# A hybrid decoder layer: the first unit of the up projection as eight plain block products, with its sums of x on VectorE

## The chip, the cores and the metric

The kernel runs as one program on the 8 cores of one Trainium2 chip (two dies of four cores). Each core computes its own share and none waits for another. The time is the device time of the slowest core, in microseconds. Engines are named as in the profile: PE is TensorE, DVE is VectorE, ACT is ScalarE, POOL is GpSimd, SP is SyncE, which only issues DMAs here.

## What is computed

One layer of a decoder trunk on a prompt of 1024 rows and on 64 sample rows, all in float32. What matters here is its first part, a gated feed-forward block in front of the attention:

```python
def swiglu(x, wi, wo):
    g, u = jnp.split(x @ wi, 2, axis=-1)
    return (jax.nn.silu(g) * u) @ wo
...
    x = layer_norm(DEEPNORM_ALPHA * x + 0.5 * swiglu(x, ffn_wi[0], ffn_wo[0]), ln_g[0], ln_b[0])
```

`x` is 1024 wide, `wi` is 1024 x 5632 (gate and up, 2816 columns each) and `wo` is 2816 x 1024. Attention, retention, the second feed-forward block and two more layer norms follow.

## The kernel before

Every core does the first feed-forward block for all 1024 rows of its input. The up projection is cut into 11 units (`UNITS`) of 256 gate columns and 256 up columns. A unit is a product of two by two blocks: weights wa11 and wa12 (gate, upper and lower 512 of the depth), wa21 and wa22 (up, the same), and x blocks b11 and b21 (left 512 rows of x, upper and lower depth), b12 and b22 (right 512 rows). Eight block products would do; the kernel does seven (`PRODS`) by the Strassen-Winograd scheme, from sums and differences of the blocks: ws1, ws2 of the weights, made anew in each unit, and x_s0 = b12 - b11, x_s1 = b22 - b12, x_s2 = b22 - x_s0, x_s3 = b21 - x_s2 of x, made once in unit 0 and used by all units.

Float32 products are made of three matmuls: each operand is split into a high part, which ACT copies out (`w_hi`, `x_hi`, into `u_hi` and `xc_hi`), and a low part, which DVE gets as the difference (`w_lo`, `x_lo`, into `u_lo` and `xc_lo`). `three` issues high by high, high by low and low by high. A block product is thus 2 tiles of 128 columns x 4 depth steps x 3 = 24 matmuls of 128x512. There are three slots for split weights, and x splits are made in two pieces (`PIECES`) of 128x1024.

The order on each engine is written out by hand, and semaphores hold it together: `u_dve` counts DVE's operations on weights, `xb_hi` and `xb_lo` the split x pieces, `xb_sum` and `xb_mid` the sums of x, `prod_done` the finished products. In unit 0 GpSimd makes x_s0, x_s1 and x_s3 (`x_sum`) and the last low part, DVE makes x_s2 between them. Products go to three pairs of PSUM banks (0, 2 and 4), from where ACT and DVE put the results together (`up_step`): s1 is product 0, g1 the gate of the left half, q_g2 an intermediate and then the gate of the right half, u1_h1 and u2_h2 the up parts and then the gated values, which GpSimd's queue stores to HBM (`spill_unit`). SP loads the first blocks in the order wa11, b11 (two pieces), wa12, b21, wa21, wa22, b12, b22, and then each unit's weights as their places come free.

The down projection follows, seven block products of 11 steps each, then the rest of the layer.

## Time and profile before

| | |
|---|---|
| time, median of 2 runs | 1133.52 us (1132.95 to 1134.09) |
| time of the profiled execution | 1132.34 us |
| its span, slowest core (core 4) | 1130.8 us; the cores from 1124.3 to 1130.8 |
| busy share of the span | PE 93%, PE weight load 79%, DVE 56%, ACT 28%, GpSimd 13% |
| chain that ended last, by engine | PE 76%, DVE 8%, DMA 8%, issue 4%, ACT 2% |

The span goes from a core's first instruction to its last one, and the time holds 1.5 us more. The profile page and the timelines are of core 4 unless a group says otherwise. A matmul's length in a row overlaps the next one's; their pace is read from the starts. Names in rows have no buffer numbers: `xc_lo<-x_s,xc_hi` is a low part of a sum of x.

### The profile page before, as it was taken

What the parts mean: (1) busy time and instruction counts of PE and PEld (TensorE: products, weight loads), DVE (VectorE), ACT (ScalarE), POOL (GpSimd) and SP (SyncE); (2) the same over time, 40 slices, a digit from 0 to 9 for tenths busy, and PEclk for the clock granted to TensorE, in tenths of its full rate; (3) what the DMA queues carried; (4) which work ended last, traced back from release to release, by engine and by line L of the source; (5) the groups of instructions that cost most, each with busy time, mean ns of one, the idle gap of its engine ahead of it and who ended that gap; (6) DMA issues with size and microseconds to landing.
All of it is one profiled execution on the core that took longest, in us unless ns stands there. A gap on an engine that the chain in (4) does not pass through costs nothing.

```text
span 1130.8 us, 15855 instructions; the slowest of 8 cores (1124.3 to 1130.8 us)
## 1 busy us (share of the span) xinstructions
PE 1051.1 (93%) x5647; PEld 894.7 (79%) x5647; DVE 628.2 (56%) x824; ACT 313.0 (28%) x497; POOL 149.0 (13%) x156
## 2 busy tenths in 40 slices
PE   4699999999999999997889989899999999899994
PEld 3578888888888888775667768777999799899994
DVE  5977566756675766556698788971015303420012
ACT  3422232222222222343334534341124410200000
POOL 2700000000000000000290420500100200100002
PEclk9799999999999999999999989999999999999997
DMA  7133332333333223897636533600546468778760
GB/s 225 42 100 112 112 122 84 111 104 108 94 98 120 103 66 109 231 245 201 204 100 175 153 102 98 201 1 1 174 150 211 143 217 254 227 261 266 255 242 22
DMA packets 72477, 165.13 MB, mean 146 GB/s; under 512 B 6620, under 2 KB 29356, under 8 KB 70988
## 3 DMA queue, kind: packets, MB, share of 16 engines
q1 hardware_dynamic: 65472, 135.88, 40.0%
q0 software_dynamic: 6784, 28.18, 6.9%
q8 instruction: 47, 0.77, 0.3%
q14 instruction: 30, 0.25, 0.1%
q10 hardware_dynamic: 144, 0.07, 0.0%
HBM read 141.60 MB, written 22.74 MB: 145 GB/s over the span
## 4 chain that ended last, share of the span: by engine, by line
PE 76%; DVE 8%; DMA 8%; issue 4%; ACT 2%; SPq 1%; POOL 1%; DVEq 0%; POOLq 0%; ACTq 0%
PE ps L1587 22%; PE ps L1404 16%; PE ps L1406 16%; PE ps L1405 16%; DMA b_raw<-in_ffn_wo 4%; DVE b_lo L1015 2%; PE ps L1409 2%; DVE h_lo L1014 1%; PE ps L1585 1%; DMA b<-in_x_cols 1%; PE ps L1523 1%; DMA h_raw<-h_spill 1%; DMA b_t<-in_ffn_wo 1%; DMA out_rs<-st 1%; DVE y L948 1%
## 5 line engine op out<-in xcount | busy, mean ns | idle before, releaser
L1404 PE MATMUL ps<-xc_hi,u_hi 128*128 128x512 f32 x616 | 242.9, 394 | 25.2 <-DVE xc_lo L979 21.6
L1405 PE MATMUL ps<-xc_lo,u_hi 128*128 128x512 f32 x616 | 242.1, 393 | 0.0
L1406 PE MATMUL ps<-xc_hi,u_lo 128*128 128x512 f32 x616 | 241.9, 393 | 0.0
L1404 PEld LDWEIGHTS ps<-xc_hi,u_hi 128*128 128x128 f32 x616 | 117.1, 190 | 51.4 <-issue 27.0
L1404 PE MATMUL ps<-b_hi,h_hi 128*128 128x512 f32 x308 | 124.5, 404 | 28.6 <-DVE b_lo L1015 28.4
L1406 PEld LDWEIGHTS ps<-xc_hi,u_lo 128*128 128x128 f32 x616 | 117.1, 190 | 24.5
L1405 PEld LDWEIGHTS ps<-xc_lo,u_hi 128*128 128x128 f32 x616 | 117.2, 190 | 24.3
L1406 PE MATMUL ps<-b_hi,h_lo 128*128 128x512 f32 x308 | 121.9, 396 | 0.0
L1405 PE MATMUL ps<-b_lo,h_hi 128*128 128x512 f32 x308 | 121.7, 395 | 0.0
L1587 PE MATMUL ps<-x,w_slot 128*128 128x144 f32 (+1 forms) x672 | 101.5, 293 | 0.0
L1404 PEld LDWEIGHTS ps<-b_hi,h_hi 128*128 128x128 f32 x308 | 58.7, 191 | 52.0 <-issue 40.5
L679 ACT ACTIVATE h_hi<-h_raw 128x512 fp32r<-128x512 f32 x77 | 48.6, 632 | 159.1 <-PE ps L1406 51.8
L1587 PEld LDWEIGHTS ps<-x,w_slot 128*128 128x128 f32 x672 | 89.5, 190 | 3.1 <-issue 1.6
L1587 PE MATMUL ps<-x2T,w_slot 128*128 128x144 f32 x704 | 88.1, 289 | 1.8 <-DVE hT L948 1.2
L1587 PEld LDWEIGHTS ps<-x2T,w_slot 128*128 128x128 f32 x704 | 87.8, 193 | 2.2 <-issue 2.2
L1014 DVE TENSOR_TENSOR h_lo<-h_raw,h_hi 128x512 fp32r<-128x512 f32 x77 | 67.3, 874 | 31.6 <-ACT b_hi L679 31.4
L679 ACT ACTIVATE u_hi<-wa 128x1024 fp32r<-128x1024 f32 x44 | 46.6, 1058 | 135.2 <-PE ps L1406 127.7
L984 DVE TENSOR_TENSOR u_lo<-wa,u_hi 128x1024 fp32r<-128x1024 f32 x44 | 54.7, 1244 | 46.1 <-ACT u_hi L679 46.1
L1406 PEld LDWEIGHTS ps<-b_hi,h_lo 128*128 128x128 f32 x308 | 58.8, 191 | 12.9
L679 ACT ACTIVATE u_hi<-ws 128x1024 fp32r<-128x1024 f32 x33 | 35.0, 1061 | 120.9 <-PE ps L1406 112.2
L1405 PEld LDWEIGHTS ps<-b_lo,h_hi 128*128 128x128 f32 x308 | 58.9, 191 | 11.4
L948 DVE SCALAR_TENSOR_TENSOR hT<-sg,ps 128x144 f32<-128x144 f32 x22 | 6.6, 303 | 75.8 <-PE ps L1587 67.9
(297 smaller groups left out, 1392.3 us busy)
## 6 DMA issues: line engine op xcount, KB each, us to landing
w_slot<-in_w_own SPq DMA_DIRECT2D x128, 512.0 KB, 4.7
wa<-in_ffn_wi SPq DMA_DIRECT2D x44, 512.0 KB, 4.1
h_raw<-h_spill SPq DMA_DIRECT2D x77, 256.0 KB, 3.7
h_spill<-tm POOLq DMA_DIRECT2D x11, 1024.0 KB, 5.5
b_raw<-in_ffn_wo SPq DMA_DIRECT2D x33, 256.0 KB, 5.0
h_spill<-u_h POOLq DMA_DIRECT2D x11, 512.0 KB, 3.3
b_t<-in_ffn_wo SPq DMA_DIRECT2D x22, 256.0 KB, 4.8
b<-in_x_cols SPq DMA_DIRECT2D x8, 512.0 KB, 12.1
```

Source lines behind the costliest of these rows:

```text
L679: ins = nc.scalar.activation(dst, src, ACT.Copy)
L948: return nc.vector.scalar_tensor_tensor(out=out, in0=in0, scalar=scalar, in1=in1, op0=op0, op1=op1)
L984: tt(u_lo[s][:], w_src[i][:], fr(u_hi[s][:]), ALU.subtract).then_inc(u_dve, 1)
L1014: tt(h_lo[s][:], h_raw[s][:], fr(h_hi[s][:]), ALU.subtract)
L1015: tt(b_lo[s][:], step_source(q, k, s), fr(b_hi[s][:]), ALU.subtract).then_inc(d_lo_ready, 1)
L1404: mm(out, a_hi, b_hi, start=first, stop=False)
L1405: mm(out, a_hi, b_lo, start=False, stop=False)
L1406: return mm(out, a_lo, b_hi, start=False, stop=last)
L1409: return nc.tensor.transpose(out, src, ident[0:rows, 0:rows])
L1523: ins = mm(bank(G_BANKS[d % 3]), y[:, t * D + d * P:t * D + (d + 1) * P], k_aged[t][:], start=t == 0, stop=t == PREV)
L1585: mm(bank(rot_bank(j), n=P), kxT[k][:, h * DK:(h + 1) * DK], w_slot[u % SLOTS][:, place * P:(place + 1) * P], start=k == 0, stop=k == dept ...
L1587: ins = mm(bank(n % 3, n=width), w_slot[u % SLOTS][:, place * P:(place + 1) * P], rhs[:, k * pitch + col:k * pitch + col + width], start=k ...
```

## The change

The first unit no longer uses the seven products. It is done as eight plain block products (`FIRST`: weight block, x block, PSUM bank), two of them summed in each of the four bank pairs 0, 2, 4 and 6, so that they use all eight banks. The four weight blocks get splits of their own, the fourth in places that s1 and u2_h2 have later (`e_hi`, `e_lo`). The gate halves go through Silu straight from banks 0 and 4, and the up halves are multiplied in from banks 2 and 6. Units 1 to 10 stay as they were, but their counts of semaphores are shifted.

The four sums of x are made on DVE, behind the splits that the first unit needs; GpSimd makes none, and its small constant loads wait for the last x block. b12 gets its split in the place of x_s3's (`x_split`), and x_s3 is made in place of b21. The splits of the sums and unit 1's first weights are queued on ACT and DVE behind waits for finished products. wa11 comes in two halves, with the first piece of b11 between them. ACT begins with a Silu of two elements, which brings the load of its table to the head of its queue.

```diff
-SUM_OF = {3: 1, 4: 0, 5: 2, 6: 1}
+FIRST = ((0, 0, 0), (1, 1, 0), (2, 0, 2), (3, 1, 2), (0, 7, 4), (1, 6, 4), (2, 7, 6), (3, 6, 6))
+FIRST_LO_AT = (2, 3, 4, 5)
+SPLIT_ORDER = (0, 1, 7, 6, 2, 3, 4, 5)
+SUM_ORDER = (4, 2, 3, 5)
...
-        b11, b21, x_s2 = [at(n, q * K, 4 * HALF) for n, q in (("b11", 38), ("b21", 46), ("x_s2", 30))]
-        b12 = at("b12", (92 + 16 * 6) * K, 4 * HALF)
-        b22, x_s0, x_s1, x_s3 = [at(n, (100 + 16 * i) * K, 4 * HALF) for n, i in (("b22", 6), ("x_s0", 4), ("x_s1", 3), ("x_s3", 5))]
-        x_block = (b11, b21, x_s2, x_s1, x_s0, x_s3, b22)
+        b11, b21 = at("b11", 38 * K, 4 * HALF), at("b21_s3", 46 * K, 4 * HALF)
+        b12, b22 = [at(n, (92 + 16 * i) * K, 4 * HALF) for n, i in (("b12", 4), ("b22", 3))]
+        x_s0, x_s1, x_s2 = [at(n, (100 + 16 * i) * K, 4 * HALF) for n, i in (("x_s0", 4), ("x_s1", 3), ("x_s2", 2))]
+        x_block = (b11, b21, x_s2, x_s1, x_s0, b21, b22, b12)
+        e_hi, e_lo = at("e_hi", 34 * K, D, FR), at("e_lo", 2 * K, D, FR)
...
-            def load_a(g, b):
-
-                if g:
+            def load_a(g, b, half=None):
+
+                if g > 1:
                     sp.wait_ge(u_dve, weight_op(g - 1, (5, 10, 7, 9)[b]))
+                elif g:
+                    sp.wait_ge(u_dve, FIRST_LO_AT[b])
                 wi = w["ffn_wi1"].rearrange("(k p) n -> p k n", p=P)
-                k0 = 4 * (b % 2)
+                k0, nk = 4 * (b % 2) + (2 if half else 0), 4 if half is None else 2
                 c0 = (b // 2) * DFF + g * 2 * P
-                dst = (wa11, wa12, wa21, wa22)[b]
-                sp.dma_start(dst[:].rearrange("p (k n) -> p k n", k=4), wi[:, k0:k0 + 4, c0:c0 + 2 * P]).then_inc(a_loaded[b], 16)
+                dst = first_src[b][:].rearrange("p (k n) -> p k n", k=4)[:, k0 % 4:k0 % 4 + nk, :]
+                sp.dma_start(dst, wi[:, k0:k0 + nk, c0:c0 + 2 * P]).then_inc(a_first if half == 0 else a_loaded[b], 16)
...
-            load_a(0, 0)
-            load_block(0, b11)
+            load_a(0, 0, 0)
+            load_block(0, b11, (0,))
+            load_a(0, 0, 1)
+            load_block(0, b11, (1,))
             load_a(0, 1)
             load_block(1, b21)
             load_a(0, 2)
...
-            x_sum(x_s0, b12, b11, landed(2), landed(0))
-            x_sum(x_s1, b22, b12, landed(3), landed(2))
-            x_sum(x_s3, b21, x_s2, landed(1), lambda p: pool.wait_ge(xb_mid, p + 1))
+            for p in range(PIECES):
+                pool.wait_ge(x_in[3][p], 16)
...
-            last = PRODS - 1
-            for p in range(PIECES):
-                pool.wait_ge(xb_hi, PIECES * last + p + 1)
-                nc.gpsimd.tensor_tensor(piece(xc_lo[last], p), piece(b22, p), fr(piece(xc_hi[last], p)), ALU.subtract).then_inc(xb_last, 1)
...
+            def x_hi_piece(x, p):
+                if x in (0, 1, 7, 6):
+                    act.wait_ge(x_in[{0: 0, 1: 1, 7: 2, 6: 3}[x]][p], 16)
+                elif x == 2:
+                    act.wait_ge(xb_sum, sum_count(2, p))
+                elif x == 5:
+                    act.wait_ge(xb_sum, sum_count(5, p))
+                    act.wait_ge(prod_done, 7)
+                else:
+                    act.wait_ge(xb_sum, sum_count(3, PIECES - 1))
+                copy(piece(x_split(x)[0], p), piece(x_block[x], p), xb_hi)
+
+            def first_hi(a, half=None):
+                cols = slice(0, D) if half is None else slice(half * 512, (half + 1) * 512)
+                act.wait_ge(a_first if half == 0 else a_loaded[a], 16)
+                copy(first_split[a][0][:, cols], first_src[a][:, cols], u_hi_ready)
...
+            act.wait_ge(half_set, 1)
+            nc.scalar.activation(st6[:, 0:2], neg_half[:], ACT.Silu)
+            for p in range(2):
+                first_hi(0, p)
+                x_hi_piece(0, p)
+            first_hi(1)
+            x_hi(1)
+            first_hi(2)
+            first_hi(3)
+            x_hi(7)
+            x_hi(6)
+            act.wait_ge(prod_done, 2)
+            nc.scalar.activation(g1[:], two_banks(0), ACT.Silu).then_inc(g1_ready, 1)
             x_hi(2)
-            for g in range(UNITS):
+            w_hi(1, 0)
+            x_hi(3)
+            w_hi(1, 1)
+            x_hi(4)
+            act.wait_ge(prod_done, 6)
+            nc.scalar.activation(q_g2[:], two_banks(4), ACT.Silu).then_inc(g2_ready, 1)
+            w_hi(1, 2)
+            x_hi(5)
...
-            def x_lo(i):
+            def x_lo(x):
                 for p in range(PIECES):
-                    dve.wait_ge(xb_hi, PIECES * i + p + 1)
-                    tt(piece(xc_lo[i], p), piece(x_block[i], p), fr(piece(xc_hi[i], p)), ALU.subtract).then_inc(xb_lo, 1)
+                    x_lo_piece(x, p)
+
+            def x_lo_piece(x, p):
+                hi, lo = x_split(x)
+                dve.wait_ge(xb_hi, split_count(x, p))
+                if x == 2:
+                    dve.wait_ge(xb_sum, sum_count(5, PIECES - 1))
+                tt(piece(lo, p), piece(x_block[x], p), fr(piece(hi, p)), ALU.subtract).then_inc(xb_lo, 1)
+
+            def x_sum(x, out, a, b):
+                for p in range(PIECES):
+                    if x == 4:
+                        dve.wait_ge(x_in[2][p], 16)
+                        dve.wait_ge(x_in[0][p], 16)
+                    elif x == 2:
+                        dve.wait_ge(x_in[3][p], 16)
+                        dve.wait_ge(xb_sum, sum_count(4, p))
+                    elif x == 5:
+                        dve.wait_ge(xb_hi, split_count(1, p))
+                        dve.wait_ge(xb_sum, sum_count(2, p))
+                    tt(piece(out, p), piece(a, p), piece(b, p), ALU.subtract).then_inc(xb_sum, 1)
+
+            def first_lo(a, half=None):
+                cols = slice(0, D) if half is None else slice(half * 512, (half + 1) * 512)
+                dve.wait_ge(u_hi_ready, 1 + half if a == 0 else 2 + a)
+                hi, lo = first_split[a]
+                tt(lo[:, cols], first_src[a][:, cols], fr(hi[:, cols]), ALU.subtract).then_inc(u_dve, 1)
...
             def h2_of(u):
                 dve.wait_ge(g2_ready, u + 1)
-                dve.wait_ge(u2_ready, u + 1)
-                stt(u2_h2[:], q_g2[:], 0.5, u2_h2[:], ALU.mult, ALU.mult).then_inc(h2_ready, 1)
+                if u:
+                    dve.wait_ge(u2_ready, u)
+                else:
+                    dve.wait_ge(prod_done, len(FIRST))
+                stt(u2_h2[:], q_g2[:], 0.5, u2_h2[:] if u else two_banks(6), ALU.mult, ALU.mult).then_inc(h2_ready, 1)
...
+            for p in range(2):
+                first_lo(0, p)
+                x_lo_piece(0, p)
+            first_lo(1)
+            x_lo(1)
+            first_lo(2)
+            first_lo(3)
+            x_lo(7)
+            x_sum(4, x_s0, b12, b11)
+            x_lo(6)
+            x_sum(2, x_s2, b22, x_s0)
+            x_sum(3, x_s1, b22, b12)
+            x_sum(5, b21, b21, x_s2)
+            dve.wait_ge(prod_done, 4)
+            dve.wait_ge(g1_ready, 1)
+            stt(u1_h1[:], g1[:], 0.5, two_banks(2), ALU.mult, ALU.mult).then_inc(h1_ready, 1)
...
+            def first_product(n):
+
+                a, x, b0 = FIRST[n]
+                w_hi, w_lo = first_split[a]
+                x_hi, x_lo = x_split(x)
+                for k in range(4):
+                    if a == 0:
+                        pe.wait_ge(u_dve, 1 + k // 2)
+                    elif k == 0:
+                        pe.wait_ge(u_dve, FIRST_LO_AT[a])
+                    if k % PIECE == 0:
+                        pe.wait_ge(xb_lo, split_count(x, k // PIECE))
+                    xs = slice(k * HALF, (k + 1) * HALF)
+                    for j in range(2):
+                        c0 = k * 2 * P + j * P
+                        ins = three(bank(b0 + j), w_hi[:, c0:c0 + P], w_lo[:, c0:c0 + P], x_hi[:, xs], x_lo[:, xs],
+                                    n % 2 == 0 and k == 0, n % 2 == 1 and k == 3)
+                ins.then_inc(prod_done, 1)
...
+                if i == 0:
+                    if g > 1:
+                        pe.wait_ge(q_ready, 2 * g - 3)
+                    else:
+                        pe.wait_ge(h1_ready, 1)
+                elif i == 1:
+                    if g > 1:
+                        pe.wait_ge(u1_ready, g - 1)
+                    else:
+                        pe.wait_ge(g1_ready, 1)
...
+                elif i == 4:
+                    if g > 1:
+                        pe.wait_ge(c12_ready, g - 1)
+                    else:
+                        pe.wait_ge(g2_ready, 1)
...
                 pe.wait_ge(u_dve, weight_op(g, LO_AT[i]))
...
-                        if g == 0 and j == 0 and k % PIECE == 0:
-                            if i == PRODS - 1:
-                                pe.wait_ge(xb_last, k // PIECE + 1)
-                            else:
-                                pe.wait_ge(xb_lo, PIECES * i + k // PIECE + 1)
+                        if g == 1 and j == 0 and k % PIECE == 0:
+                            pe.wait_ge(xb_lo, split_count(i, k // PIECE))
...
-            for g in range(UNITS):
+            for n in range(len(FIRST)):
+                first_product(n)
+            for g in range(1, UNITS):
                 for i in range(PRODS):
                     up_product(g, i)
```

DVE's queue in unit 0, with the waits of each instruction in brackets, first before the change. xc_lo is the low part of an x block, x_s a sum of x, ws a sum of weights:

```order
L992 TENSOR_TENSOR ws1<-wa21,wa22 128x1024 [waits a_loaded2,a_loaded3]
L994 TENSOR_TENSOR ws2<-ws1,wa11 128x1024 [waits u_dve]
L984 TENSOR_TENSOR u_lo2<-ws2,u_hi2 128x1024 [waits u_hi_ready]
L1154 TENSOR_TENSOR x_s2<-b22,x_s0 128x1024 [waits x_in3_0,xb_sum]
L1154 TENSOR_TENSOR x_s2<-b22,x_s0 128x1024 [waits x_in3_1,xb_sum]
L979 TENSOR_TENSOR xc_lo2<-x_s2,xc_hi2 128x1024 [waits xb_hi] x2
L996 TENSOR_TENSOR wa21<-wa11,wa21 128x1024
L1159 TENSOR_TENSOR g1<-s1,ps 128x1024 [waits s1_ready,prod_done]
L979 TENSOR_TENSOR xc_lo3<-x_s1,xc_hi3 128x1024 [waits xb_hi] x2
L984 TENSOR_TENSOR u_lo0<-wa21,u_hi0 128x1024 [waits u_hi_ready]
L979 TENSOR_TENSOR xc_lo4<-x_s0,xc_hi4 128x1024 [waits xb_hi] x2
```

And now, from the weight block wa22 on:

```order
L1036 TENSOR_TENSOR e_lo<-wa22,e_hi 128x1024 [waits u_hi_ready]
L1017 TENSOR_TENSOR xc_lo5<-b12,xc_hi5 128x1024 [waits xb_hi] x2
L1030 TENSOR_TENSOR x_s0<-b12,b11 128x1024 [waits x_in2_0,x_in0_0]
L1030 TENSOR_TENSOR x_s0<-b12,b11 128x1024 [waits x_in2_1,x_in0_1]
L1017 TENSOR_TENSOR xc_lo6<-b22,xc_hi6 128x1024 [waits xb_hi] x2
L1030 TENSOR_TENSOR x_s2<-b22,x_s0 128x1024 [waits x_in3_0,xb_sum]
L1030 TENSOR_TENSOR x_s2<-b22,x_s0 128x1024 [waits x_in3_1,xb_sum]
L1030 TENSOR_TENSOR x_s1<-b22,b12 128x1024 x2
L1030 TENSOR_TENSOR b21_s3<-b21_s3,x_s2 128x1024 [waits xb_hi,xb_sum] x2
L980 SCALAR_TENSOR_TENSOR u1_h1<-g1,ps 128x1024 [waits prod_done,g1_ready]
L1017 TENSOR_TENSOR xc_lo2<-x_s2,xc_hi2 128x1024 [waits xb_hi,xb_sum] x2
L1041 TENSOR_TENSOR u_lo1<-wa11,u_hi1 128x1024 [waits u_hi_ready]
```

The two rows of x_s2 stood behind two weight sums and waited for GpSimd's x_s0; now all eight sum pieces stand behind the splits of plain blocks, and the weight operations of unit 1 follow them.

ACT's queue from its start, before the change:

```order
L679 ACTIVATE u_hi0<-wa11 128x1024 [waits a_loaded0]
L679 ACTIVATE xc_hi0<-b11 128x1024 [waits x_in0_0]
L679 ACTIVATE xc_hi0<-b11 128x1024 [waits x_in0_1]
L679 ACTIVATE u_hi1<-wa12 128x1024 [waits a_loaded1]
L679 ACTIVATE xc_hi1<-b21 128x1024 [waits x_in1_0]
L679 ACTIVATE xc_hi1<-b21 128x1024 [waits x_in1_1]
L679 ACTIVATE s1<-ps 128x1024 [waits prod_done]
L679 ACTIVATE u_hi2<-ws2 128x1024 [waits u_dve]
L679 ACTIVATE xc_hi2<-x_s2 128x1024 [waits xb_mid] x2
```

And now (first the start, then the place where it turns from unit 0 to unit 1):

```order
L777 ACTIVATE ln_stats<-neg_half 128x2 [waits half_set]
L687 ACTIVATE u_hi0<-wa11 128x512 [waits a_first]
L687 ACTIVATE xc_hi0<-b11 128x1024 [waits x_in0_0]
L687 ACTIVATE u_hi0<-wa11 128x512 [waits a_loaded0]
L687 ACTIVATE xc_hi0<-b11 128x1024 [waits x_in0_1]
...
L687 ACTIVATE xc_hi5<-b12 128x1024 [waits x_in2_0]
L687 ACTIVATE xc_hi5<-b12 128x1024 [waits x_in2_1]
L687 ACTIVATE xc_hi6<-b22 128x1024 [waits x_in3_0]
L687 ACTIVATE xc_hi6<-b22 128x1024 [waits x_in3_1]
L788 ACTIVATE g1<-ps 128x1024 [waits prod_done]
L687 ACTIVATE xc_hi2<-x_s2 128x1024 [waits xb_sum] x2
L687 ACTIVATE u_hi1<-wa11 128x1024 [waits a_loaded0,prod_done]
```

The copy of s1 and the splits of sums are gone from the first unit's path, and two elements of Silu stand in front of the first split.

GpSimd's queue in unit 0, before the change:

```order
L543 TENSOR_TENSOR x_s0<-b12,b11 128x1024 [waits pool_step,x_in2_0,x_in0_0]
L543 TENSOR_TENSOR x_s0<-b12,b11 128x1024 [waits x_in2_1,x_in0_1]
L543 TENSOR_TENSOR x_s1<-b22,b12 128x1024 [waits x_in3_0,x_in2_0]
L543 TENSOR_TENSOR x_s1<-b22,b12 128x1024 [waits x_in3_1,x_in2_1]
L543 TENSOR_TENSOR x_s3<-b21,x_s2 128x1024 [waits x_in1_0,xb_mid]
L543 TENSOR_TENSOR x_s3<-b21,x_s2 128x1024 [waits x_in1_1,xb_mid]
L564 DMA kdec<-c_kdec 128x32
```

And now:

```order
L544 MEMSET neg_half 128x2
L576 DMA kdec<-c_kdec 128x32 [waits half_set,x_in3_0,x_in3_1]
L576 DMA qdec<-c_qdec 128x4
L576 DMA sinks<-c_sinks 128x8
...
L579 DMA sinks_s<-c_sinks_s 64x2
L563 DMA h_spill<-u1_h1 128x1024 [waits h1_ready]
L565 DMA h_spill<-u2_h2 128x512 [waits h2_ready]
```

All eight tensor operations are gone; the constant loads wait for b22, and the stores of unit 0 follow them.

## Rows read from the trace of the kernel before

**Rows 1.** Windows by stage, core 4: window, its length, busy us (instructions), clock.
```profile
72.00:452.00 380.00, 380.00 (x1678) 314.63 (x1678) 254.98 (x240) 103.85 (x104) 17.47 (x33) 1.00 0.33 104
```

**Rows 2.** TensorE's timeline, core 4: start, length, instruction, [idle before it, releaser].
```profile
10.88 0.77 PE L1404 MATMUL ps<-xc_hi,u_hi 128*128 128x512 f32 x1 [10.88 <-DVE xc_lo L979]
...
16.14 0.44 PE L1404 MATMUL ps<-xc_hi,u_hi 128*128 128x512 f32 x1
...
34.87 0.76 PE L1404 MATMUL ps<-xc_hi,u_hi 128*128 128x512 f32 x1 [10.34 <-DVE xc_lo L979]
...
46.13 0.47 PE L1404 MATMUL ps<-xc_hi,u_hi 128*128 128x512 f32 x1 [2.70 <-DVE u_lo L984]
...
70.70 0.39 PE L1404 MATMUL ps<-xc_hi,u_hi 128*128 128x512 f32 x1
...
76.14 0.39 PE L1404 MATMUL ps<-xc_hi,u_hi 128*128 128x512 f32 x1
```

**Rows 3.** Windows of core 4 where TensorE's matmuls are slow or follow an idle time.
```profile
10.88:16.14 5.26, 5.26 (x13) 4.15 (x13) 2.52 (x3) 2.11 (x2) 0.00 (x0) 1.00 0.99 312
...
34.80:40.02 5.22, 4.74 (x10) 3.31 (x11) 5.22 (x2) 0.00 (x0) 5.22 (x2) 0.50 0.00 0
...
46.90:50.26 3.36, 3.36 (x10) 2.62 (x8) 3.36 (x4) 3.36 (x5) 0.00 (x0) 0.51 0.51 158
```

**Rows 4.** ScalarE's timeline, core 4.
```profile
5.92 1.28 ACT L679 ACT_TABLE_LOAD   x1 [5.92 <-DMA wa<-in_ffn_wi]
...
8.18 1.04 ACT L679 ACTIVATE xc_hi<-b 128x1024 fp32r<-128x1024 f32 x1
9.76 1.06 ACT L679 ACTIVATE xc_hi<-b 128x1024 fp32r<-128x1024 f32 x1 [0.54 <-DMA b<-in_x_cols]
...
14.91 1.06 ACT L679 ACTIVATE xc_hi<-b 128x1024 fp32r<-128x1024 f32 x1 [2.28 <-DMA b<-in_x_cols]
16.27 1.06 ACT L679 ACTIVATE xc_hi<-b 128x1024 fp32r<-128x1024 f32 x1 [0.30 <-DMA b<-in_x_cols]
...
76.46 1.03 ACT L679 ACTIVATE s<-ps 128x1024 f32<-128x1024 f32 x1 [3.01 <-PE ps L1406]
```

**Rows 5.** DVE's timeline, core 4.
```profile
9.52 1.22 DVE L979 TENSOR_TENSOR xc_lo<-b,xc_hi 128x1024 fp32r<-128x1024 f32 x1
...
18.96 1.22 DVE L992 TENSOR_TENSOR ws<-wa 128x1024 f32<-128x1024 f32 x1 [0.31 <-DMA wa<-in_ffn_wi]
...
24.79 6.64 DVE L1154 TENSOR_TENSOR x_s<-b,x_s 128x1024 f32<-128x1024 f32 x2
...
37.95 3.38 DVE L996 TENSOR_TENSOR wa<-wa 128x1024 f32<-128x1024 f32 x1
```

**Rows 6.** GpSimd's timeline, core 4.
```profile
20.75 12.89 POOL L543 TENSOR_TENSOR x_s<-b 128x1024 f32<-128x1024 f32 x4 [19.59 <-DMA b<-in_x_cols]
33.60 6.66 POOL L543 TENSOR_TENSOR x_s<-b,x_s 128x1024 f32<-128x1024 f32 x2
```

**Rows 7.** Timelines of core 1 (first two rows) and core 7: first matmul, first copy s.
```profile
12.28 0.77 PE L1404 MATMUL ps<-xc_hi,u_hi 128*128 128x512 f32 x1 [12.28 <-DVE xc_lo L979]
...
78.48 1.03 ACT L679 ACTIVATE s<-ps 128x1024 f32<-128x1024 f32 x1 [3.01 <-PE ps L1406]
...
12.74 0.77 PE L1404 MATMUL ps<-xc_hi,u_hi 128*128 128x512 f32 x1 [12.74 <-DVE xc_lo L979]
...
77.21 1.03 ACT L679 ACTIVATE s<-ps 128x1024 f32<-128x1024 f32 x1 [3.02 <-PE ps L1406]
```

**Rows 8.** All cores: span and mean granted clock of TensorE.
```profile
core 1: 1129.6 us, clock 0.982
...
core 4: 1130.8 us, clock 0.983
...
core 7: 1129.3 us, clock 0.976
```

**Rows 9.** TensorE's waits, core 4, 450 to 800 us: us, times, longest.
```profile
PE ps L1404 <- DVE b_lo L1015: 28.4, 26, 4.4
```

152 lines of the change are left out of this document (60 added, 92 removed).

## The prediction

> **What bounds the kernel now.** Three views, in this order. The windows by stage [rows 1] show TensorE busy 380.00 of 380.00 us from 72 to 452 us, which is the up projection from its second unit on. So whatever brings the second unit forward moves the end by as much, unless something later takes it back; one engine, TensorE, is the bound, and nothing can be won there but by starting earlier.
>
> TensorE's own timeline [rows 2] says when. The first matmul starts at 10.88 us. Idle times of 10.34 and 2.70 us stand at the end of later rows (34.87 and 46.13 us), and each one's releaser is a DVE operation. Two equal rows of the second unit, 70.70 and 76.14 us, are one product (24 matmuls) apart: 5.44 us, or 0.2267 us a matmul. From the start to 16.14 us there are 12 matmuls in 5.26 us, 0.44 each, which at the fast rate take 2.72. That is the pace of the lower of TensorE's two levels, although the record of that stretch counts 1.00 [rows 3]; the engine had done nothing before. After the idle 10.34 us it grants 0.50 from 34.80 to 40.02 us, and after the idle 2.70 us it grants 0.51 from 46.90 to 50.26 us.
>
> Unit 0 costs, from these rows: 7 products of 5.44 us are 38.1 us, and they take from 10.88 us to the start of unit 1. That start is read from ScalarE's copy of the first result of unit 1, which begins 5.76 us after it on core 4 (first matmul of unit 1 at 70.70 us, copy at 76.46 us [rows 2, 4]). So 70.70 − 10.88 = 59.8 us for 38.1 us of work: 21.7 us lost, 13 of them in the two idle times and the rest at the lower clock and in small waits.
>
> Why DVE is late is in its rows and GpSimd's [rows 5, 6]. A DVE subtraction of 128x1024 takes 1.22 us alone (9.52 us), but two take 6.64 us and one 3.38 us while GpSimd works on its own sums. GpSimd takes 12.89 us for four and 6.66 for two, from 20.75 to 40.2 us. The third product needs x_s2, which is a DVE subtraction that waits for GpSimd's x_s0, then is split by ScalarE and DVE.
>
> **The change, part by part.**
>
> Removed: all idle times of unit 0 after its start, if nothing takes their place. The eight plain products need no sum of anything. Their inputs are the four weight blocks, the four x blocks and the splits of these.
>
> Added: one product, 5.44 us. The eight are 43.5 us at the fast rate.
>
> The slow stretch at the start stays, since TensorE is idle before it as now: product 0 takes 5.26 us for its first 12 matmuls and 2.72 for the others, 7.98 us. The stretches from 34.80 and from 46.90 us go with the idle times before them. So unit 0 ends 7.98 + 7 × 5.44 = 46.1 us after TensorE's first matmul, if each input is in time.
>
> The start. Now ScalarE waits for the whole first weight block (5.92 us), loads its table in 1.28 us, splits the block and then x (8.18 us) [rows 4]. DVE follows at 9.52 us and is done at 10.74, TensorE starts at 10.88 us. In the new order the table is loaded by an activation that waits only for a memset at the head of GpSimd's program, half a weight block comes first, and the x piece follows it with 0.25 MB less ahead of it. At 312 GB/s in the stretch [rows 3] 0.25 MB are 0.84 us. The x piece has landed by 8.18 us and not before about 7.6, since 0.5 MB behind 5.92 us at that rate take 1.7. Less 0.84 that is 6.8 to 7.3 us. The chain behind it: ScalarE 1.04, a handoff of some 0.15, DVE 1.22, and 0.14 to TensorE, 2.55 us. Start: 9.3 to 9.9 us. If the halves bring nothing and only the table goes, it is near 10.9. I take 9.7, nearer to the landing rows than to no gain, because both the table and the second half of the split really leave this chain. On cores 1 and 7 the first matmul is at 12.28 and 12.74 us [rows 7], later for later landings; I take the same 1.1 off, up to 1.6 and down to nothing.
>
> Are the inputs in time on core 4? Product 0 ends at 9.7 + 8.0 = 17.7 us. Its second x piece landed at 9.76 us [rows 4] and is split by about 12.5, needed at 15.0. Product 1 needs the split of b21, which landed at 14.91 and 16.27 us: 14.91 + 2.4 = 17.3 us, and the second piece by 18.7, needed at 20.4. That is the tightest place, 0.4 us of room. Products 2 and 3 start at 23.1 and 28.6 us. Their weight blocks had both landed by 18.96 us, when DVE's sum of the two starts [rows 5]. Product 4, at 34.0 us, needs b12, whose first piece had landed when GpSimd starts at 20.75 us [rows 6]; product 5, at 39.4 us, needs b22. The block of b22 is the last of 6 MB, which at 312 GB/s behind some 2.5 us are in by 23. So only product 1 is near its inputs.
>
> The x sums on DVE. They follow the splits in the order of the change: from 21.5 us on DVE has x_lo of b12, the sum x_s0, x_lo of b22, then x_s2, x_s1 and x_s3, each in two pieces, 12 operations. At the unhindered 1.22 us they take 14.6 us: done near 36 us, with x_lo of b22 near 29 (due at 39.4). I cost these sums at nothing, because TensorE's plain products run over them. If that cover were gone, the six sum pieces would cost 7.3 us. GpSimd has no arithmetic left in that time; it only starts eight small constant DMAs and then waits. On SyncE the extra DMA is one more issue of about 0.5 us, ahead of the second x piece, which has more than 2 us of room. The loads of unit 1 are issued once the first splits are done, behind all x loads, and have 25 us.
>
> New waits. DVE waits for product 3 (34.0 us) before the first gated product, and ScalarE for products 0 and 1, 5, 6 and 7 before it evacuates or splits into a buffer. Queued behind ScalarE's wait for product 5 (45.0 us) are the first weight split of unit 1 and the splits of x_s1 and x_s0. Split of unit 1's first weights: ScalarE by 46.1 us, DVE by 47.3; due at 55.8. The next ones: two weight sums and two x pieces bring DVE to 51.9 us, the second weights to 53.1, due at 61.2; the third wait for product 7 at 55.8 us and are ready near 58.3, due at 66.7. All have 8 us of room, as much as one and a half products.
>
> The sum on core 4: 9.7 + 46.1 = 55.8 us for the start of unit 1 where it was 70.7: −14.9 us. Core 1: 12.28 − 1.1 + 46.1 = 57.3 against 78.48 − 5.76 = 72.7: −15.4. Core 7: 57.7 against 71.45: −13.7. The spans of the three longest cores [rows 8] become 1115.9, 1114.2 and 1115.6 us, so core 4 or 7 stays the slowest. The profiled execution had a time of 1132.34 us at a span of 1130.8, 1.5 more, and the median of the two timed runs is 1133.5, another 1.2 more. 1115.9 + 1.5 + 1.2 = **1118.6 us**, I say 1118.5, or 1.3% faster.
>
> The Trainium skill has a rule that would give another sum (TensorE: Matmul & The Clock Gate, the part on the HAM clock gate, its note on the peak-current limiter): a die whose third core starts dense matmuls goes to 13/16 of the clock. The trace doesn't bear it out: eight cores run dense from 72 to 452 us at a granted clock of 1.00 [rows 1]. By the page the first unit, now dense too, would take 10 us more (an estimate from its 13/16), and the sum would be 1128.5.
>
> **Rivals.**
>
> A gap inside the first unit. Product 1 has 0.4 us of room on core 4, and landing times differ between cores by as much as 2 us (see the three first matmuls). A gap of 0.5 us costs itself. One like that of 2.70 us also brings back the lower clock: 9 matmuls at 0.43 for 0.23 us, 1.8 us more, together 4.5: **1123 us**. For it: in-order landings with nothing in reserve. Against it: such a gap needs b21 2.7 us later than it landed, and the bytes ahead of it are the same.
>
> Given back later. After the up projection core 4 waits 28.4 us in 26 places for the splits of the down projection [rows 9], which hang on DMA loads. If a few of these get longer when all cores come earlier, some 5 us return: **1123.5 us**. Against it: these waits hang on loads that are issued by the same chain, which moves as a whole.
>
> Slower, by DVE. From 21.5 us on the change puts 24 DVE operations of 128x1024 (the 12 above, and the later splits and sums) ahead of product 2 of unit 1, besides the one gated product. If an operation with two inputs in SBUF takes T, the weights of product 0 are ready at 21.5 + 1.2 + 15 T, of product 1 after 20 T, of product 2 after 24 T. The starts in the kernel before are 70.7, 76.1 and 81.6 us; so the gain is gone from T = 2.45 us on. At the 3.32 us of the row beside GpSimd (6.64 for two) product 2 would start at 102.4 us: 21 us later, **1154 us**. Against it: at 9.52 us T is 1.22 with all DMA queues busy (0.99 of their time in that stretch), so DMA traffic doesn't do it, and GpSimd has no arithmetic left. A rule of the skill (SBUF — State Buffer, Who interferes with whom) says that a DVE instruction with two SBUF inputs contends only with a GpSimd instruction that reads SBUF; by that rule T stays 1.22.
>
> It does less than it says. The pieces and the table bring nothing at the start, so it stays at 10.9 and 12.7 us, and the other idle times go: 1.1 us less gain, 1119.7. That is inside the range of the forecast.
>
> **How the numbers follow.** Forecast as summed, 1115.5 to 1121: 0.75. Gap in the first unit, 1121 to 1125: 0.10. Given back later, around 1123.5: 0.08. A start still earlier or another slowest core, below 1115.5: 0.04. Slower by DVE: 0.02. The rule of the clock as a mechanism of this kernel, a first unit at 0.81 and 1128.5 us: 0.01. The bounds of the start are −1.1 and +0.5 us and a timed median differs from run to run by some 1 us. The range 1114.5 to 1123.5 us takes in the forecast, most of the gap, and half of the given-back case: about 0.85. A difference under 2% (22.7 us) is what a measurement of this kernel hardly tells from no change. Faster by over 2% needs a time below 1110.9 and thus 7 us that no row offers: 0.02. Slower by over 2% is the DVE case and worse: 0.01. Within 2%: 0.97.
>
> **What the profile of the changed kernel would show.** First matmul on the slowest core at 9.3 to 11.7 us; no idle time of TensorE over 0.5 us before unit 1; 12 or so matmuls at 0.43 us and then none; ScalarE's first copy s1 of unit 1 5.8 us after its start, near 61.6 us on core 4 (76.46 before); DVE's x_s subtractions at 1.2 us each; GpSimd without any tensor operation before the layer norm; from unit 1 on TensorE without idle time, for 380 us. The forecast is wrong if TensorE idles at product 1 or at the seam to unit 1, if the lower clock lasts beyond the first product, or if the stretch from unit 1 to the end is no longer 1060 us on core 4.

## The result, and the profile after

The changed kernel takes **1117.65 us** (median of 7 runs, 1116.27 to 1121.67), beside 1133.08 for the kernel before on the same chip (median of 6). The ratio is 0.9865, 95% interval 0.9848 to 0.9883: 1.35% faster, which is within the 2% that count as no change. Forecast were 1118.5 us and a range of 1114.5 to 1123.5. The profiled execution took 1119.07 us at a span of 1117.2 us, again on core 4. In the later sessions pairs of cores often ran at a mean granted clock of 0.96 or less, whatever the kernel, so the experiments below are read from the stretch up to unit 1 and from the spans of cores at 0.975 or more.

The spans of all cores of the changed kernel; core 4 had 1130.8 at 0.983 [rows 8]:

```profile
core 0: 1113.0 us, clock 0.987
core 1: 1110.7 us, clock 0.985
core 2: 1106.0 us, clock 0.990
core 3: 1112.4 us, clock 0.987
core 4: 1117.2 us, clock 0.984
core 5: 1113.3 us, clock 0.986
core 6: 1109.2 us, clock 0.988
core 7: 1113.5 us, clock 0.988
```

TensorE's timeline of core 4 answers to [rows 2]. The row at 9.98 is the only one before unit 1 with an idle time in brackets:

```profile
9.98 0.76 PE L1466 MATMUL ps<-xc_hi,u_hi 128*128 128x512 f32 x1 [9.98 <-DVE xc_lo L1017]
...
18.34 0.39 PE L1466 MATMUL ps<-xc_hi,u_hi 128*128 128x512 f32 x1
...
56.41 0.39 PE L1466 MATMUL ps<-xc_hi,u_hi 128*128 128x512 f32 x1
```

Product 0 runs from 9.98 to 18.34, and 38.07 us later, exactly seven products of 5.44, unit 1 starts at 56.41. It started at 70.70. The windows show where product 0 lost time and that nothing was lost later (columns as in [rows 1]: length, then busy us and instructions of PE, PE weight load, DVE, ACT, POOL, then clock, DMA share and GB/s):

```profile
9.98:15.66 5.68, 5.68 (x13) 4.43 (x14) 2.95 (x4) 3.14 (x3) 0.00 (x0) 1.00 0.97 302
58.00:438.00 380.00, 380.00 (x1678) 314.77 (x1677) 257.13 (x241) 104.37 (x104) 17.14 (x32) 1.00 0.33 102
```

Thirteen matmuls in 5.68 us are 0.44 each, the pace of the lower of the two levels, after which all run at 0.2267. The record again says 1.00 there, as it did before [rows 3]. The 380 us of unit 1 and on are without a gap at the same 1678 matmuls as before [rows 1]; all eight cores have this stretch busy and at 1.00, before and after.

ScalarE's timeline, core 4. The first half weight block is split at 4.62 (before, the table was loaded at 5.92 to 7.20 and the split of the whole block came behind it [rows 4]), the first x piece at 7.45 instead of 8.18, and s1 of unit 1 is copied at 62.11 instead of 76.46:

```profile
1.59 1.28 ACT L777 ACT_TABLE_LOAD   x1 [1.59 <-POOL neg_half L544]
...
4.62 0.63 ACT L687 ACTIVATE u_hi<-wa 128x512 fp32r<-128x512 f32 x1 [1.53 <-DMA wa<-in_ffn_wi]
7.45 1.06 ACT L687 ACTIVATE xc_hi<-b 128x1024 fp32r<-128x1024 f32 x1 [2.20 <-DMA b<-in_x_cols]
...
14.46 1.06 ACT L687 ACTIVATE xc_hi<-b_s 128x1024 fp32r<-128x1024 f32 x1 [0.70 <-DMA b_s<-in_x_cols]
...
62.11 1.03 ACT L687 ACTIVATE s<-ps 128x1024 f32<-128x1024 f32 x1 [2.48 <-PE ps L1468]
```

DVE's timeline, core 4. The x sums (line 1030) now take 2.35 us for two, where they took 6.64 for two [rows 5] and GpSimd's 12.89 for four [rows 6]. Before the first weight split of unit 1 DVE idles 7.93 us:

```profile
15.62 1.23 DVE L1017 TENSOR_TENSOR xc_lo<-b_s,xc_hi 128x1024 fp32r<-128x1024 f32 x1 [0.53 <-ACT xc_hi L687]
...
31.00 2.35 DVE L1030 TENSOR_TENSOR x_s<-b 128x1024 f32<-128x1024 f32 x2
33.27 2.35 DVE L1030 TENSOR_TENSOR b_s<-b_s,x_s 128x1024 f32<-128x1024 f32 x2
...
36.67 2.35 DVE L1017 TENSOR_TENSOR xc_lo<-x_s,xc_hi 128x1024 fp32r<-128x1024 f32 x2
46.96 1.23 DVE L1041 TENSOR_TENSOR u_lo<-wa,u_hi 128x1024 fp32r<-128x1024 f32 x1 [7.93 <-ACT u_hi L687]
```

GpSimd has no tensor operation in that time, only constant DMAs from 25.37 us on and then the stores. Its page row shows 11% busy where it was 13%, and the chain of work that ended last is 81% TensorE:

```profile
PE 1055.3 (94%) x5671; PEld 901.7 (81%) x5671; DVE 607.6 (54%) x821; ACT 311.5 (28%) x497; POOL 121.9 (11%) x148
...
PE 81%; DVE 7%; DMA 5%; issue 3%; ACT 2%; SPq 1%; POOL 1%; POOLq 0%; DVEq 0%; ACTq 0%
```

TensorE's waits of core 4 from 440 to 790 us answer to [rows 9], 28.4 us in 26 places; the gain isn't given back there:

```profile
PE ps L1466 <- DVE b_lo L1071: 27.3, 23, 5.9
```

Over all eight cores the mean first matmul went from 11.83 to 10.34 us, the mean start of unit 1 from 71.14 to 55.97 (the s copy less 5.76 us, as in the prediction; this is how all starts below are read), which is 15.2 us, and the mean span from 1127.7 to 1111.9, which is 15.8.

### The profile page after: what moved, and what is told of

Same layout as the page of the kernel before. It is cut to its first block, busy times and chain, and to the rows that moved or that the text cites. A ratio compares the mean times of both kernels' runs of the same rounds, so it can differ in the third digit from the quotient of the medians.

```text
span 1117.2 us, 15892 instructions; the slowest of 8 cores (1106.0 to 1117.2 us)
## 1 busy us (share of the span) xinstructions
PE 1055.3 (94%) x5671; PEld 901.7 (81%) x5671; DVE 607.6 (54%) x821; ACT 311.5 (28%) x497; POOL 121.9 (11%) x148
## 4 chain that ended last, share of the span: by engine, by line
PE 81%; DVE 7%; DMA 5%; issue 3%; ACT 2%; SPq 1%; POOL 1%; POOLq 0%; DVEq 0%; ACTq 0%
PE ps L1676 23%; PE ps L1466 17%; PE ps L1468 17%; PE ps L1467 17%; DMA b_raw<-in_ffn_wo 4%; DVE b_lo L1071 2%; PE ps L1471 2%; DVE h_lo L1070 1%; PE ps L1674 1%; PE ps L1612 1%; DVE y L980 1%; DMA b_t<-in_ffn_wo 1%; ACT h_hi L687 1%; DMA b<-in_x_cols 1%; ACT b_hi L687 1%
## 5 line engine op out<-in xcount | busy, mean ns | idle before, releaser
L1466 PE MATMUL ps<-xc_hi,u_hi 128*128 128x512 f32 x608 | 238.0, 391 | 10.0 <-DVE xc_lo L1017 10.0
L1467 PE MATMUL ps<-xc_lo,u_hi 128*128 128x512 f32 x608 | 237.7, 391 | 0.0
L1468 PE MATMUL ps<-xc_hi,u_lo 128*128 128x512 f32 x608 | 237.6, 391 | 0.0
L1466 PE MATMUL ps<-b_hi,h_hi 128*128 128x512 f32 x308 | 125.3, 407 | 27.3 <-DVE b_lo L1071 27.3
L1466 PEld LDWEIGHTS ps<-xc_hi,u_hi 128*128 128x128 f32 x608 | 114.8, 189 | 33.9 <-issue 10.0
L1467 PEld LDWEIGHTS ps<-xc_lo,u_hi 128*128 128x128 f32 x608 | 114.9, 189 | 23.8
L687 ACT ACTIVATE u_hi<-wa 128x1024 fp32r<-128x1024 f32 (+1 forms) x44 | 45.7, 1040 | 142.1 <-PE ps L1468 138.4
L1041 DVE TENSOR_TENSOR u_lo<-wa,u_hi 128x1024 fp32r<-128x1024 f32 x40 | 48.8, 1220 | 43.1 <-ACT u_hi L687 43.1
L687 ACT ACTIVATE u_hi<-ws 128x1024 fp32r<-128x1024 f32 x30 | 31.8, 1061 | 109.7 <-PE ps L1468 109.7
```

What stands on the lines that cost most here:

```text
L687: ins = nc.scalar.activation(dst, src, ACT.Copy)
L1041: tt(u_lo[s][:], w_src[i][:], fr(u_hi[s][:]), ALU.subtract).then_inc(u_dve, 1)
L1466: mm(out, a_hi, b_hi, start=first, stop=False)
L1467: mm(out, a_hi, b_lo, start=False, stop=False)
L1468: return mm(out, a_lo, b_hi, start=False, stop=last)
```

## The experiments

The first two columns are means over the eight cores of one profile. The third is TensorE's idle time between the first matmul and unit 1, the range over the cores. The last is the mean span of all cores at 0.975 or more in all runs of that kernel, less that of the kernel before on the same chip, with its 95% interval; it leaves out the cores whose clock fell late in the layer (last section). Starts without an edit scatter: two profiles of the changed kernel gave 55.97 and 55.86, and kernels whose start nothing should move 55.62 to 56.03. Differences below 0.4 us say nothing.

| kernel | first matmul | unit 1 | idle between | spans, difference |
|---|---|---|---|---|
| before | 11.83 | 71.14 | 13.2 to 14.7 | 0 |
| changed | 10.34 | 55.97 | 0 | |
| changed, once more | 10.13 | 55.86 | 0 | -15.9 (±1.5) |
| sums on GpSimd | 9.93 | 55.64 | 0 | -14.6 (±1.5) |
| seven products, all on DVE | 11.93 | 67.47 | 8.7 to 11.3 | -5.0 (±1.8) |
| first block whole | 11.25 | 56.79 | 0 | -15.8 (±1.4) |
| late table | 10.28 | 56.03 | 0 | -14.5 (±2.0) |
| sums three times | 10.07 | 56.77 | 0 to 1.5 | -13.2 (±1.3) |
| sums four times | 10.02 | 67.57 | 7.8 to 10.2 | -4.9 (±1.2) |
| b21 late | 10.00 | 60.53 | 1.1 to 3.9 | -11.8 (±1.4) |
| warm start | 10.08 | 55.20 | 0 to 1.6 | -15.2 (±1.1) |
| warm start, reordered | 10.21 | 54.25 | 0 to 0.9 | -16.1 (±1.3) |
| reordered alone | 9.95 | 55.62 | 0 | -14.6 (±1.5) |

### Which half of the change does it: the sums' engine, or the plain products

Two runs complete a square. One keeps the plain products and puts the sums back on GpSimd:

```diff
@@ DVE
-            x_sum(4, x_s0, b12, b11)
             x_lo(6)
-            x_sum(2, x_s2, b22, x_s0)
-            x_sum(3, x_s1, b22, b12)
-            x_sum(5, b21, b21, x_s2)
@@ GpSimd
...
+                    nc.gpsimd.tensor_tensor(piece(out, p), piece(a, p), piece(b, p), ALU.subtract).then_inc(xb_sum, 1)
...
+            x_sum(4, x_s0, b12, b11)
+            x_sum(2, x_s2, b22, x_s0)
+            x_sum(3, x_s1, b22, b12)
+            x_sum(5, b21, b21, x_s2)
```

> The changed kernel with the four x sums back on GpSimd (eight plain products kept; ScalarE and GpSimd get the two waits that the order on DVE made unneeded). My theory: the plain products cover the sums wherever they are made, and what the sums cost before was that the third product waited for them. GpSimd's eight pieces at about 3.3 us each run from some 21 to 48 us; DVE's operations beside them go up to 3.3 us; the low part of x_s2 has to wait for x_s3 and is done near 50 us, the first weights of unit 1 near 51, due at 56. So unit 1 starts at the same time, and the time is 1117.7 us, at most 1.5 more. Rival (the contention is what the change removed, and putting the sums on DVE is a good part of the gain): DVE's queue falls behind, TensorE idles at the seam to unit 1, and 5 us or more come back: 1123 us or above.

Unit 1 starts at 55.64 on the mean, and TensorE has no idle time before it. Yet DVE is as slow beside GpSimd as it ever was. Core 3, DVE:

```profile
21.50 12.74 DVE L1033 TENSOR_TENSOR xc_lo<-b,xc_hi 128x1024 fp32r<-128x1024 f32 x4 [0.62 <-ACT xc_hi L702]
34.82 1.22 DVE L996 SCALAR_TENSOR_TENSOR u_h<-g,ps 128x1024 f32<-128x1024 f32 x1 [0.57 <-PE ps L1467]
43.68 2.36 DVE L1033 TENSOR_TENSOR xc_lo<-x_s,xc_hi 128x1024 fp32r<-128x1024 f32 x2 [7.64 <-POOL b_s L584]
46.78 1.23 DVE L1044 TENSOR_TENSOR u_lo<-wa,u_hi 128x1024 fp32r<-128x1024 f32 x1 [0.74 <-ACT u_hi L702]
```

and GpSimd of the same core:

```profile
20.45 6.05 POOL L584 TENSOR_TENSOR x_s<-b 128x1024 f32<-128x1024 f32 x2 [19.29 <-DMA b<-in_x_cols]
26.45 6.72 POOL L584 TENSOR_TENSOR x_s<-b,x_s 128x1024 f32<-128x1024 f32 x2
33.13 5.74 POOL L584 TENSOR_TENSOR x_s<-b 128x1024 f32<-128x1024 f32 x2
38.83 4.74 POOL L584 TENSOR_TENSOR b_s<-b_s,x_s 128x1024 f32<-128x1024 f32 x2
```

Four splits take 3.19 us each instead of 1.22, GpSimd is done at 43.6 us, DVE waits 7.64 us for it, and the first weights of unit 1 are ready at 48.0 for a product that starts near 56. Once plain products run over the sums, it makes no difference to the start of unit 1 where they are made. The trace agrees here with the Trainium skill (SBUF — State Buffer, Who interferes with whom), that a DVE instruction with two inputs in SBUF contends with a GpSimd instruction that reads SBUF.

The other run keeps the seven products of the kernel before and puts every x operation on DVE:

```diff
@@ GpSimd
-            x_sum(x_s0, b12, b11, landed(2), landed(0))
-            x_sum(x_s1, b22, b12, landed(3), landed(2))
-            x_sum(x_s3, b21, x_s2, landed(1), lambda p: pool.wait_ge(xb_mid, p + 1))
...
-                nc.gpsimd.tensor_tensor(piece(xc_lo[last], p), piece(b22, p), fr(piece(xc_hi[last], p)), ALU.subtract).then_inc(xb_last, 1)
@@ DVE
+                x_sum(x_s0, b12, b11, p)
...
+                x_sum(x_s1, b22, b12, p)
...
+                            x_sum(x_s3, b21, x_s2, p)
...
-                    if g == 0 and i + 3 < PRODS - 1:
+                    if g == 0 and i + 3 < PRODS:
```

> The kernel before with its seven products in unit 0, but with all x sums and the last low part on DVE, none on GpSimd. My theory: of the 21.7 us lost in unit 0 a part is the slowed DVE and GpSimd work and a part the dependence of product 2 on two sums in a row. Without GpSimd the chain is: x_s0 24 to 26 us, x_s2 to 28.6, its split to 31, so product 2 starts near 30 us and not 34.9, product 3 near 39 us, and unit 1 starts near 61 us: 9 to 10 us off, 1123.5 us. The plain products are then worth the other 6. Rival (the contention was all of it): 1118 us. Rival (the sums cost as much on DVE, since it does them one after another): less than 4 us off, 1130 us.

Expected was unit 1 at 61; it came at 67.47, only 3.7 us before the kernel before, and spans 5.0 us shorter (±1.8). So the theory's size was wrong, and what came is the rival's case, that the sums cost nearly as much on DVE. TensorE of core 0:

```profile
29.10 0.47 PE L1403 MATMUL ps<-xc_hi,u_hi 128*128 128x512 f32 x1 [4.81 <-DVE xc_lo L964]
...
38.29 0.47 PE L1403 MATMUL ps<-xc_hi,u_hi 128*128 128x512 f32 x1 [1.86 <-DVE u_lo L969]
...
53.15 0.47 PE L1403 MATMUL ps<-xc_hi,u_hi 128*128 128x512 f32 x1 [3.47 <-DVE u_h L1041]
```

and its window from 22 to 60 us:

```profile
22.00:60.00 38.00, 27.86 (x106) 21.50 (x105) 37.57 (x33) 15.94 (x16) 4.41 (x8) 0.91 0.22 66
```

The same window of the kernel before, core 0:

```profile
22.00:60.00 38.00, 24.07 (x87) 18.23 (x86) 37.23 (x20) 16.00 (x17) 29.29 (x16) 0.82 0.20 58
```

In both kernels DVE is busy for over 37 of the 38 us, but not with the same: before with 20 operations, of which those beside GpSimd's work took up to 3.4 us, here with 33 of 1.14 to 1.22 us, none of them slowed. In this scheme each product of unit 0 wants an x sum and its split (up to four operations), a weight split and often a weight sum, and the evacuation of a result, and with all of it on one engine that engine is full. Moving the sums thus trades slowed operations for more of them. What the slowing alone costs in the kernel before is not shown by any run: 20 operations at 1.22 us would be 24.4 us of the 38, but no kernel has GpSimd's sums without the contention. TensorE waits 10.1 us in three places, and behind the idle 4.81 and 3.47 us 7 matmuls each came at 0.43 us; behind the 1.86 us none did.

The square reads 71.14, 67.47, 55.64, 55.97. The two kernels with plain products also have the earlier start (next section), so the part of the first unit is read from the first matmul to unit 1: 59.31, 55.54, 45.71, 45.63 us. Moving the sums alone is worth 3.8 us, the plain products alone 13.6, both 13.7; the other 1.5 of the 15.2 us are the start. What the plain products bring is not that something is faster: they are 43.5 us of TensorE work that asks for no sum, while the sums are made.

### The start: halves, table

```diff
-            load_a(0, 0, 0)
-            load_block(0, b11, (0,))
-            load_a(0, 0, 1)
-            load_block(0, b11, (1,))
+            load_a(0, 0)
+            load_block(0, b11)
```

> The changed kernel with the first weight block in one load, the early table kept. The prediction priced the half ahead of x at 0.84 us of landing time: the first matmul, 10.34 us as a mean over the cores after the change, should come near 11.2 us. If the halves bring nothing, it stays at 10.3 (cores differ by up to 1.6 us in one run, so the mean of eight is read). Time 1118.5 us, within the scatter of single runs.

ScalarE still splits the block in two halves here, both behind the one load. First matmul 11.25 and unit 1 56.79, so the halves are worth 0.9 and 0.8 us, as forecast (0.84). It is one profile, but the eight that load halves and have no matmuls ahead begin at 9.93 to 10.34.

```diff
-            nc.scalar.activation(st6[:, 0:2], neg_half[:], ACT.Silu)
```

> The changed kernel without the Silu of two elements at the head of ScalarE's queue, the halves kept. After the change ScalarE waits 2.20 us for the first x piece behind the first half block, and the table takes 1.28 us, so that the load of the table would fit into this wait: the mean first matmul stays at 10.3 us. If the table is on the path, it goes to 11.6. The prediction counted both steps together; this run and the one with the whole block tell them apart.

First matmul 10.28, unit 1 56.03: nothing. ScalarE of core 3 shows why:

```profile
5.67 1.28 ACT L687 ACT_TABLE_LOAD   x1 [5.67 <-DMA wa<-in_ffn_wi]
6.96 0.63 ACT L687 ACTIVATE u_hi<-wa 128x512 fp32r<-128x512 f32 x1
7.87 1.06 ACT L687 ACTIVATE xc_hi<-b 128x1024 fp32r<-128x1024 f32 x1 [0.28 <-DMA b<-in_x_cols]
```

The table and the half split end at 7.59, and the x piece lands 0.28 us later. What ends last at the start is the landing of x, and beside the half block the early table only moves an idle time. With the whole block it is otherwise. In the kernel before, ScalarE's first x split stood 2.25 us or so behind the landing of wa11 (table, then the whole block), and on six of eight cores it found x already there. With the whole block and the early table it waits for x on every core, 0.97 to 2.25 us; core 4:

```profile
7.98 1.06 ACT L685 ACTIVATE xc_hi<-b 128x1024 fp32r<-128x1024 f32 x1 [0.97 <-DMA b<-in_x_cols]
```

There x came 1.59 to 2.87 us behind wa11. By these rows the early table would be worth 0.3 us with a whole block (an estimate: the mean over the cores of what 2.25 us exceed these distances).

### How deep the cover is: sums three and four times

```diff
+                    for _ in range(2 if x != 5 else 0):
+                        link(tt(piece(out, p), piece(a, p), piece(b, p), ALU.subtract))
                     tt(piece(out, p), piece(a, p), piece(b, p), ALU.subtract).then_inc(xb_sum, 1)
```

In the second of the two kernels `range(2` is `range(3`. `link` makes each wait for the one before it.

> The changed kernel with six of its eight sum pieces (x_s0, x_s2, x_s1) computed three times, 12 DVE operations more, each with a wait on itself: 12 x 1.33 = 16 us. The prediction cost the sums at nothing under the plain products. DVE waits 7.9 us for ScalarE's first split of unit 1 in the trace after the change, and its weights are done at 48.2 us where they are due at 56.3. With 16 us more the first weights of unit 1 are ready near 56.1 us: unit 1 starts within 0.5 us of where it did, and the time is 1117.7 us, at most 1 more. Rival (some other wait hangs on the sums, such as x_s2's split for product 2 or the gated product): 3 us or more slower.

> As the run before, with each of the six pieces computed four times: 18 operations, 24 us. This is past the point where the cover ends. The first weights of unit 1 are ready near 64 us, 7.8 us late; TensorE idles that long at the seam, and its matmuls are at the lower level for some 5 us after it (2.5 us more), so unit 1 ends 8 to 11 us later: 1126 to 1128.5 us. This also prices the rival of the prediction in which DVE is late. If it is no slower than the run before, the cover is larger than I hold.

Twelve more operations of some 1.3 us (3.88 for a chained three) are 15.5 us: unit 1 at 56.77, 0.8 later where at most 0.5 was expected, with an idle time at the seam on five cores. Core 2, TensorE:

```profile
57.35 0.47 PE L1468 MATMUL ps<-xc_hi,u_hi 128*128 128x512 f32 x1 [1.50 <-DVE u_lo L1043]
```

With eighteen more, some 23 us, the same place on core 0, and the DVE row that it waits for:

```profile
65.66 0.77 PE L1468 MATMUL ps<-xc_hi,u_hi 128*128 128x512 f32 x1 [8.90 <-DVE u_lo L1043]
```

```profile
64.19 1.22 DVE L1043 TENSOR_TENSOR u_lo<-wa,u_hi 128x1024 fp32r<-128x1024 f32 x1
```

Mean start 67.57, 11.6 us later: 7.8 to 9.6 of idle time at the seam, and matmuls at 0.43 us behind it. So the cover is some 15 to 16 us. The rows of the changed kernel say the same: DVE idles 7.93 us before 46.96, and those weights are ready at 48.2, 8.2 us before unit 1, together 16.1. DVE as the bound of the first unit is a real mechanism with a point from which it decides, and the change stays 16 us on the good side of it.

This profile also has an idle time that its edit has no part in. On cores 0 and 4 product 1 waits 0.65 and 0.53 us for b21, whose first piece is split in front of all sums; core 0:

```profile
18.39 0.47 PE L1468 MATMUL ps<-xc_hi,u_hi 128*128 128x512 f32 x1 [0.65 <-DVE xc_lo L1017]
```

None of the other profiles with this order of products and loads, and without matmuls ahead, has it.

### The tight place: b21 behind two weight blocks

```diff
             load_a(0, 1)
-            load_block(1, b21)
             load_a(0, 2)
             load_a(0, 3)
+            load_block(1, b21)
```

> The changed kernel with x block b21 loaded behind the weight blocks wa21 and wa22 instead of ahead of them, so that product 1 waits. It prices the rival of a gap inside the first unit. b21's first piece lands 1 MB later, 3.3 us: split near 20.2 us on core 4 where product 0 ends at 18.3, a gap of about 2 us, and the lower level returns for some 3 us if it acts as after the 2.70 us of idle time in the kernel before. 2 us by itself, 3.5 to 4 with the clock: 1119.7 or 1121.5 us.

TensorE of core 2:

```profile
9.46 0.76 PE L1466 MATMUL ps<-xc_hi,u_hi 128*128 128x512 f32 x1 [9.46 <-DVE xc_lo L1017]
...
19.79 0.47 PE L1466 MATMUL ps<-xc_hi,u_hi 128*128 128x512 f32 x1 [2.61 <-DVE xc_lo L1017]
```

and its window behind the gap:

```profile
20.20:24.00 3.80, 3.80 (x12) 2.93 (x11) 3.80 (x4) 3.80 (x5) 0.00 (x0) 0.55 1.02 338
```

The gap at product 1 is 3.05 us on the mean (1.06 to 3.85) where about 2 was expected, and unit 1 starts 4.56 later: some 1.5 us are the lower clock after it, and behind the shortest gap, 1.06 us on core 6, no matmul was slow. That is about the price that the prediction gave its first rival, 4.5 for a gap of 2.7. The ratio of the times to the kernel before was 1.0001 (0.98 to 1.02), too wide to tell; the spans of cores at 0.975 or more were 11.8 us (±1.4) below those of before, where the changed kernel, on another chip, has 15.9 (±1.5).

### What is left at the start: TensorE already fast when the input comes

```diff
+        warm = at("warm", 18 * K, 512, FR)
...
+            nc.vector.memset(fr(warm[:]), 0.0).then_inc(half_set, 1)
...
+            pe.wait_ge(half_set, 2)
+            for _ in range(20):
+                mm(bank(7), warm[:, 0:P], warm[:], start=True, stop=True)
```

> The changed kernel with 20 matmuls of 128x512 on a zeroed tile ahead of everything on TensorE, into a bank that is written anew later. What is left to win at the start is the stretch at the lower level: 12 to 14 matmuls at 0.43 us after the first real one, 2.5 to 3 us in all. The 20 matmuls start near 2 us, 12 of them take 5.2 us, the rest 1.8, so they end near 9 us, ahead of the first real one at 10. Expected: real matmuls at 0.227 us from the first on, and 1115.0 us. Rival: the first 10 us are warmed but the level falls again before the real work, nothing gained; or all 20 run at the lower level, end at 10.6 and delay the cores that start early by up to 1 us.

A miss. Seven cores have no slow matmul in product 0, but unit 1 starts at 55.20, 0.77 earlier and not 2.7. TensorE of core 2 shows what came in place of the slow stretch:

```profile
1.88 7.08 PE L1559 MATMUL ps<-warm 128*128 128x512 f32 x20 [1.88 <-DVE warm L1200]
9.88 0.47 PE L1468 MATMUL ps<-xc_hi,u_hi 128*128 128x512 f32 x1 [0.93 <-DVE xc_lo L1018]
...
13.21 0.47 PE L1468 MATMUL ps<-xc_hi,u_hi 128*128 128x512 f32 x1 [0.34 <-DVE xc_lo L1018]
...
16.37 0.47 PE L1468 MATMUL ps<-xc_hi,u_hi 128*128 128x512 f32 x1 [0.19 <-DVE xc_lo L1018]
```

The releaser of each is the split of an x piece (second half of b11, then b21), which ScalarE starts when its DMA lands. The slow stretch hid these landings; without it they are the bound. On core 5 the matmuls ahead ended early, 2.68 us of idle time followed, and 8 matmuls of product 0 were slow again. To test that reading, the next kernel asks for b21 one product later, and uses 22 matmuls:

```diff
-FIRST = ((0, 0, 0), (1, 1, 0), (2, 0, 2), (3, 1, 2), ...
+FIRST = ((0, 0, 0), (2, 0, 2), (1, 1, 0), (3, 1, 2), ...
...
+            load_a(0, 2)
             load_a(0, 1)
             load_block(1, b21)
-            load_a(0, 2)
```

> The changed kernel with two edits. (1) 22 matmuls 128x512 on a zeroed tile, from about 1.9 us, as in the warm start before. (2) The first unit's eight block products in another order: the two that need b11 alone come first (first and third weight block, banks 0 and 2), then the two of b21, so that the second product asks for 1 MB less (wa21 instead of wa12 and b21). Theory: what held the warm start to a gain of 0.8 us was the arrival of b21 for the second product (gaps of 0.19 to 1.41 us there) and of the second half of b11 (0.17 to 0.34 us), since a TensorE that is fast from the first product asks for its input sooner. With b21 wanted one product (5.4 us) later its gaps go to 0, those inside the first product stay; unit 1 then starts at 10.1 + 8 x 5.44 + 0.3 = 53.9 on the mean of cores, against 55.97 in the changed kernel and 55.20 in the warm start, and the time is 2.1 below the changed kernel's: 1115.6. Rival: the first product itself is held by its DMAs and the order moves the wait only, since the same bytes are wanted by the third product and the second needs wa21 in any case: a gap of 0.5 to 1 us at the second or third product, unit 1 at 54.9 to 55.3, the time 1116.8. Second rival: the cores whose input comes late (first matmul at 12 us) fall back to the slow pace in the first product, as one did before: unit 1 on that core at 56, and the time, which is the slowest core's, as in the changed kernel, 1117.6.

Unit 1 at 54.25, 1.6 us before the changed kernel beside it (55.86) and nearer to the theory's 53.9 than to the rival's 54.9. No core has a gap at the second or third product; one has 0.91 us inside the first. What the second rival foresaw happened on one core, though its first matmul came at 10.44 us and not at 12. Cores 4 and 5, TensorE:

```profile
10.08 0.47 PE L1468 MATMUL ps<-xc_hi,u_hi 128*128 128x512 f32 x1 [0.43 <-DVE xc_lo L1018]
```

```profile
10.44 0.47 PE L1468 MATMUL ps<-xc_hi,u_hi 128*128 128x512 f32 x1 [1.81 <-DVE xc_lo L1018]
```

Core 5, with the longer idle time, had 8 slow matmuls again and unit 1 at 55.61; core 4 had none and 53.62. So what held the warm start back were the landings, and that is shown. That the kernel as a whole gets faster is not: spans of cores at 0.975 or more were 1110.7 us against 1110.9 for the changed kernel in the same session (the difference ±1.6), and the medians 1141.72 and 1141.29.

> The changed kernel with the first unit's products in the order of the run above, without the matmuls ahead of them. Theory: in the changed kernel nothing waits after the first matmul, so the order is worth nothing there: first matmul 10.3, unit 1 at 56.0 on the mean of cores (55.7 to 56.3), no idle time of TensorE between, time 1117.6, ratio to the changed kernel 1.000. Rival: wa21 ahead of wa12 and b21 delays them (1 MB, some 3 us at 312 GB/s), and the third product, 5.4 us later than the second, comes with them: a gap below 0.5 us at it, unit 1 at 56.3 and up.

The order alone gives 55.62, no idle time, and spans 1112.2 (±1.2): within the scatter of the changed kernel, as expected. It only matters once TensorE is fast from the start. Against the kernel before on this chip both reordered kernels were about as much faster as the changed kernel in the result: ratios 0.9868 (0.9826 to 0.9911) with the matmuls ahead and 0.9856 (0.9807 to 0.9904) without.

> The changed kernel once more, without an edit, as the measure for the two runs beside it on the same chip. Theory: the share of the time that is the kernel's own is fixed, first matmul 10.3 and unit 1 at 56.0 on the mean of cores (within 0.3), time 1117.65 within 2. Rival: the start depends on the chip and the session: first matmul and unit 1 apart from the first profile by over 0.5 us, in which case the gains of 0.8 us read from single profiles (warm start, half a block) are inside that scatter and are not shown.

The repeat: first matmul 10.13 and unit 1 55.86, within 0.3 of the first profile. Its lowest time is 1116.72 us, beside 1117.65 in the result, but its median 1141.29: on some cores the clock fell late in the layer (last section).

## Why the prediction was right, step by step

**What bounds the kernel.** Right: unit 1 came 14.3 us earlier on core 4, its span fell by 13.6, and over eight cores 15.2 and 15.8. The rest, from unit 1 to the end, took 1060.8 us where 1060.1 was before.

**Start.** Forecast 9.7 us on core 4 with bounds of 9.3 and 10.9, measured 9.98; on cores 1 and 7, where 1.1 us off was taken, it was 2.2 and 2.9 (10.13 and 9.83), beyond the bound of 1.6. The halves are worth what they were priced at. The table did leave the chain, as said, but beside the half block this brought nothing (10.28 us without it, 10.34 with it).

**Slow first product.** The stretch stays, as said. 8.36 us instead of 7.98 on core 4, since 13 matmuls were slow and not 12 and the next one in part; other cores had 7 to 13.

**Seven fast products without a gap.** Right to 0.01 us (38.07). The tightest place had more room than said: the split of b21's first piece was done at 16.85 for a product at 18.34, 1.5 us instead of 0.4, because product 1 came 0.6 later and the landing 0.45 earlier. That the place is real and what a gap there costs, the late b21 showed, and two cores in the profile with the sums four times had one of 0.5 to 0.65 us without any change to it.

**Sums at nothing.** Right, and the room was under-read: 8 us were given for the weights of unit 1, but the sums also have DVE's 7.93 idle us in front of these, so 16.

**Why DVE was late before.** The reading of the rows was right: DVE was slowed by GpSimd. But taking this away by moving the sums brought only 3.8 of the 13.7 us, since DVE is then full of operations at their own pace; how much the slowing alone cost stays open. The forecast didn't hang on it, since it rested on TensorE's products not needing DVE's sums at all.

**Sum.** 56.41 against 55.8 for unit 1 and 1117.2 against 1115.9 for the span: 0.6 from the start and the first product, 0.7 from the rest. The offsets went the other way: the profiled execution was 1.9 above its span (1.5 said), but the median lay 1.4 below it and not 1.2 above. That last term was taken from one profile and two runs and is scatter; it made up for the span, so the agreement within 0.9 us is in part luck.

**Rivals.** No gap arose in the changed kernel's two profiles; nothing was given back (27.3 us of waits against 28.4); DVE's operations stayed at 1.14 to 1.23 us, far below the 2.45 from which the change would have lost. "It does less than it says" was wrong too: the mean start gained 1.5 us, of which 0.9 are the halves. Of the other 0.6 the early table is some 0.3 by the estimate above, and some 0.15 is the shorter way from the x split to the first matmul: 2.53 or 2.54 us on every core with the weights split in halves, 2.67 on the mean before. What is left of the 0.6 is less than the scatter of the starts. The clock at 13/16, which the Trainium skill (TensorE: Matmul & The Clock Gate, the HAM clock gate, the note on the peak-current limiter) lets one expect with three dense cores on a die, is not what this trace shows: 1.00 for 380 us on eight cores, now with a dense first unit ahead. The level itself, 0.81, does come in later profiles, but elsewhere and by pairs of cores (last section).

## What to carry to other kernels

Where an engine of the pipeline's head can't keep up (here DVE with sums and splits), the cheapest cure may be more work for the bound engine that needs none of it: TensorE's loss before unit 1 on core 4 fell from 21.7 us to 2.9 (46.43 us from the first matmul for 43.5 of work) for one extra product of 5.44. Before moving work away from a suspected contention, count the operations of the engine that gets it at their undisturbed time: here DVE was full of them. And an idle time removed at a start exposes what it hid, so name the next landing and its distance.

## What the runs showed of the hardware that was not expected

- Matmuls on zeros ahead of the first real product made it fast, if little idle time followed: with 1.55 us (core 7, reordered) no matmul of product 0 was slow, with 1.81 us (core 5) and 2.68 us (core 5, warm start) eight were, at 0.43 us. But the length of the idle time alone doesn't settle it: in the seven products with all sums on DVE 1.86 us (core 0) had no slow matmul behind them and 1.87 us (core 4) had seven.
- The clock fell to 0.81 late in the layer, in nine of the thirteen profiles, on one to three pairs of cores (0 and 1, 2 and 3, and so on) and never on a single core, while the other cores of the die kept 1.00. Changed kernel, once more, cores 0 and 2, the same 40 us:

```profile
1000.00:1040.00 40.00, 40.00 (x273) 40.00 (x272) 2.43 (x8) 2.62 (x9) 0.00 (x0) 0.81 0.73 223
...
1000.00:1040.00 40.00, 40.00 (x328) 40.00 (x328) 3.04 (x10) 2.91 (x10) 0.00 (x0) 1.00 0.86 271
```

  Core 0 ended at 1135.5 us and core 2 at 1110.7, a difference larger than what the change brings. In the up projection (72 to 438 us) all cores of all profiles have 1.00. The profiles don't show why a pair falls.
- The clock record reads 1.00 in the first stretch although 13 matmuls take 5.68 us there; behind an idle time later it reads 0.55 (20.20 to 24.00 in the late b21).
- DVE runs two-input operations of 128x1024 at a distance of 1.14 us in a row (two between 31.00 and 33.27 in the changed kernel), less than the 1.22 us of a single one with which the prediction summed.
- GpSimd needs twice DVE's time for a sum of 128x1024 even while DVE idles: 4.74 us for two at 38.83, inside DVE's 7.64 idle us before 43.68. Beside DVE a pair took up to 6.72 us, 3.36 each.
